# Loading the input by quarters and turning most of it between the products

## The chip, the cores and the metric

One Trainium2 chip, one NeuronCore. The metric is the time of one execution on the device in microseconds (us); a lower time is better. TensorE (PE) does matrix products and transposes, VectorE (DVE) and ScalarE (ACT) work on elements, GpSimd (POOL) builds small tables, SyncE (SP) issues nearly all of the loads.

## The reference

One block of a streaming encoder, 256 tokens by 2048 features in float32: a projection, two kinds of attention on 32 heads, an output projection with a layer norm, then a mixture of 32 experts in 4 groups with 2 experts for each token, and a second layer norm.

```python
proj = jnp.matmul(x, w_in[l])                    # x 256 x 2048, w_in 2048 x 4608
qa, ka, va, qb, kb, vb = jnp.split(proj, splits, axis=-1)
oa = chunked_relbias_attention(qa, ka, va, rel_bias_a[l])
ob = sliding_gqa_sinks(qb, kb, vb, t5_bias, sinks_b[l])
mixed = jnp.concatenate([rms_norm(oa, gain_a[l]), rms_norm(ob, gain_b[l])], axis=-1)
x = layer_norm(ALPHA * x + jnp.matmul(mixed, w_out[l]), ln1_g[l], ln1_b[l])
ffn = hier_moe(x, w_group[l], b_group[l], w_router[l], b_router[l], w_gate[l], w_up[l], w_down[l])
x = layer_norm(ALPHA * x + ffn, ln2_g[l], ln2_b[l])
```

## The kernel before, in words

The five engines run programs of their own, written out by hand, and meet at semaphores. Within an engine the instructions run in the order in which they stand.

**The projection.** `w_in` is cut into 9 units of 512 columns, and a unit into 4 parts (PARTS) of 4 chunks (PC) of 128 rows, so that a part is 128 partitions by 2048 elements, 1024 KB. There are 36 parts of `w_in` and 16 of `w_out`, and they pass through 6 places (PLACES) of a ring in SBUF. To keep the precision with the fast float32r products, each operand is split in two: ScalarE copies it to a rounded high half, VectorE subtracts that from the raw value in place, and TensorE does three products (lines 1295 to 1297, high by high, high by low, low by high). For a part these are `split_hi` (line 745) and `split_lo` (line 945); they run three parts ahead of the products (LEAD). A chunk of a unit takes 12 matmuls with 256 moving columns (units 0 to 3), and a unit 16 chunks, `kc` 0 to 15; chunks 0 to 3 read part 0, chunks 4 to 7 part 1, and so on.

**The input.** x must stand with its features on the partitions. `turn(n)` (line 1286) transposes two chunks of 128 features of both token tiles, four transposes into one bank of PSUM; n runs from 0 to 7, in banks 4 to 7 in turn. ScalarE copies the bank to the high half (`x_hi`, line 739), and VectorE makes the low half, in the columns of `x_sb` that the transposes have read (`x_lo`, line 937). TensorE does all eight turnings in front of the first product. The first four need the first half of x (`x_landed[0]`), the last four the second half, and turning n from 4 on waits until `x_lo` has emptied its bank (`xT_split`).

**Orders.** SP issues the first half of x, part 0, the second half of x, parts 1 to 3, then waits until POOL has built a small bias table (`ext_built`), stores that to DRAM (line 486) and goes on with part 4. From part 6 on each load waits until TensorE has read the part whose place it takes (`part_read`, line 489). ScalarE does `x_hi` 0 to 3, `split_hi(0)`, `x_hi` 4 to 7, `split_hi(1)` and `(2)`, then waits for the stored bias table (`ext_stored`, line 757) before it goes on with `split_hi(3)`. VectorE follows in the same order. Where the order of TensorE comes to chunk `kc` of unit 0 it waits for `xT_split`, and at the first chunk of a part for `part_split`.

The loads of the experts' weights (line 511) wait for the reads of `w_out` parts and then for the products that empty their places. TensorE's expert products are on lines 1573 and 1584.

Of the kernel before, what the change touches and what calls it, by code (L numbers as in the profile page):

```python
# [22 lines left out]
P = 128  # L23
# [3 lines left out]
D = 2048  # L27
KC = D // P
# [18 lines left out]
PLACES = 6  # L47
LEAD = 3
HOST = 6
EXPERT_HALVES = 6  # L50
PARTS = 4
PC = KC // PARTS
# [34 lines left out]
def build(nc, x, w_in, rel_bias_a, sinks_b, gain_a, gain_b, w_out, ln1_g, ln1_b, w_group, b_group,  # L87
          w_router, b_router, w_gate, w_up, w_down, ln2_g, ln2_b, t5_bias, out):
    f32 = mybir.dt.float32
# [3 lines left out]
    ALU = mybir.AluOpType  # L93
# [6 lines left out]
    with ctx:  # L100
# [3 lines left out]
        def sem(name):  # L104
            return ctx.enter_context(nc.semaphore(name))
# [15 lines left out]
        ident = sb("ident", [P, P])  # L121
# [84 lines left out]
        slot_no = reg_v[:, 4096:4352]  # L206
        slot_now = reg_v[:, 4352:4352 + BLOCK]

        x_landed = [sem(f"x_landed{k}") for k in range(2)]
        part_landed = [sem(f"part_landed{r}") for r in range(PLACES)]  # L210
        part_hi = sem("part_hi")
        part_split = sem("part_split")
# [151 lines left out]
        def raw_part(i):  # L364

            return ring[i % PLACES // 2][:, place_cols(i, False)]

        def lo_part(i):
            return ring_r[i % PLACES // 2][:, place_cols(i, False)]

        def hi_part(i):
            return ring_r[i % PLACES // 2][:, place_cols(i, True)]
# [100 lines left out]

        @block.sync
        def _(sp):
            def x_half(half):
                cols = slice(half * D // 2, (half + 1) * D // 2)
                sp.dma_start(x_sb[:, :, cols], x_v[:, :, cols]).then_inc(x_landed[half], 16)

            x_half(0)  # L480
            for i in range(ALL_PARTS):
                u, q = part_unit(i)
                src = (win_v if i < IN_PARTS else wout_v)[:, q * PC:(q + 1) * PC, u * 512:(u + 1) * 512]
                if i == PARTS:
                    sp.wait_ge(ext_built, 1)
                    sp.dma_start(ext_dram.ap().rearrange("(a h) n -> h a n", a=2), ext_sb).then_inc(ext_stored, 16)
                if i >= PLACES:
                    sp.wait_ge(part_read, i - PLACES + 1)
                sp.dma_start(raw_part(i).rearrange("p (c n) -> p c n", n=512), src).then_inc(part_landed[i % PLACES], 16)
                if i == 0:  # L490
                    x_half(1)
                if i == 3 * PARTS:
                    sp.dma_start(sinks[:, :], sinks_b.broadcast_to([P, HEADS_A])).then_inc(consts_landed, 16)
                    sp.dma_start(gain_rows[0:8, :], gain_a[0].rearrange("(c p) -> c p", p=P)).then_inc(consts_landed, 16)
                    sp.dma_start(gain_rows[8:16, :], gain_b[0].rearrange("(c p) -> c p", p=P)).then_inc(consts_landed, 16)
                    sp.dma_start(gain_rows[16:32, :], ln1_g[0].rearrange("(c p) -> c p", p=P)).then_inc(consts_landed, 16)
                    sp.dma_start(gain_rows[32:48, :], ln1_b[0].rearrange("(c p) -> c p", p=P)).then_inc(consts_landed, 16)
                    sp.dma_start(ln_cols[:, 0, :], ln1_g[0].rearrange("(p c) -> p c", c=KC)).then_inc(consts_landed, 16)
                    sp.dma_start(ln_cols[:, 1, :], ln1_b[0].rearrange("(p c) -> p c", c=KC)).then_inc(consts_landed, 16)
                    sp.dma_start(w_route[:, :, 0:GROUPS], w_group[0].rearrange("(c p) n -> p c n", p=P)  # L500
                                  ).then_inc(consts_landed, 16)
                    sp.dma_start(w_route[:, :, GROUPS:], w_router[0].rearrange("(c p) n -> p c n", p=P)
                                  ).then_inc(consts_landed, 16)
                    sp.dma_start(b_route[:, 0:GROUPS], b_group.broadcast_to([P, GROUPS])).then_inc(consts_landed, 16)
                    sp.dma_start(b_route[:, GROUPS:], b_router.rearrange("l g e -> l (g e)").broadcast_to([P, EXPERTS])
                                  ).then_inc(consts_landed, 16)
                if i == IN_PARTS + PLACES - 1:
                    sp.dma_start(x_sb, x_v).then_inc(x_again, 16)

            def expert_half(e, j):  # L510
                sp.dma_start(half_ring[half_place(e, j)], half_src[j][expert(e)]
                             ).then_inc(half_landed[half_place(e, j)], 16)

            half_read = (gate_begun, gate_filled, up_begun, up_filled, y_begun, y_filled)
            ends = None
            for e in range(EXPERTS):
                for j in range(EXPERT_HALVES):
                    k = e * EXPERT_HALVES + j
                    if k < 2 * SLOTS:
                        sp.wait_ge(part_read, (44, 44, 47, 48, 49, 50, 52, 52)[k])  # L520
                    elif k < HALVES:
                        sp.wait_ge(rowmax, HEADS)
                        sp.wait_ge(o_filled, PAIRS)
                    else:
                        before_e, before_j = divmod(k - HALVES, EXPERT_HALVES)
                        if k == HALVES:
                            sp.wait_ge(gained, TILES)
                            for which, row in enumerate((ln2_g, ln2_b)):
                                for q in range(QUARTERS):
                                    sp.dma_start(ln2_rows[q * BLOCK:(q + 1) * BLOCK, which, :],  # L530
                                                 row[:, q * QD:(q + 1) * QD].broadcast_to([BLOCK, QD])).then_inc(ln2_landed, 16)
                            sp.wait_ge(blocks_ready, 1)
                        if before_j == 0:
                            ends = sp.value_load(blocks[0:1, EXPERTS + before_e + 1:EXPERTS + before_e + 2], min_val=1, max_val=64)
                        sp.wait_ge(half_read[before_j], ends)
                    expert_half(e, j)

            for j in range(OUT_UNITS):  # L540
                cols = slice(j % 2 * D // 2, (j % 2 + 1) * D // 2)
                sp.wait_ge(y_final, j + 1)
                sp.dma_start(out_v[:, j // 2, cols], out_all[:, j // 2, cols]).then_inc(out_stored, 16)
            sp.wait_ge(out_stored, 16 * OUT_UNITS)
# [179 lines left out]
        def _(act):  # L724
            a = nc.scalar
# [10 lines left out]
            def x_hi(fills):  # L736
                for n in fills:
                    act.wait_ge(xT_filled, n + 1)
                    a.copy(xT_hi[:, 2 * n:2 * n + 2, :], ps[:, 4 + n % 4, :].rearrange("p (c n) -> p c n", n=SEQ)
                           ).then_inc(xT_hi_ready, 1)  # L740

            def split_hi(i):

                act.wait_ge(part_landed[i % PLACES], 16 * (i // PLACES + 1))
                a.copy(hi_part(i), raw_part(i)).then_inc(part_hi, 1)  # L745

            def evacuate(k):
# [1 line left out]
                proj_out(k, 0, lambda o, i, s: a.activation(o, i, ACT.Copy, scale=s)).then_inc(proj_act, 1)  # L749


            x_hi(range(KC // 4))
            split_hi(0)
            x_hi(range(KC // 4, KC // 2))
            for i in range(1, LEAD):
                split_hi(i)
            act.wait_ge(ext_stored, 16)

            def swap_keys():
# [158 lines left out]
        def _(dve):  # L918
# [22 lines left out]

            def split_lo(i):

                dve.wait_ge(part_hi, i + 1)
                v.tensor_tensor(lo_part(i), raw_part(i), hi_part(i).bitcast(f32), ALU.subtract).then_inc(part_split, 1)  # L945

            def evacuate(k):
# [64 lines left out]
                    if last:  # L1012
                        statistics(t)

            x_lo(range(KC // 4))
            split_lo(0)
            x_lo(range(KC // 4, KC // 2))
            for i in range(1, LEAD):
                split_lo(i)
            for i in range(ALL_PARTS):  # L1020
                if i % PARTS == 0 and 0 < i <= IN_PARTS:
                    if i == 3 * PARTS:
# [256 lines left out]
        def _(pe):  # L1279
# [16 lines left out]
                p.matmul(out_, fh, ml, start=False, stop=False)  # L1296
                return p.matmul(out_, fl, mh, start=False, stop=last)  # L1297

            pe.wait_ge(consts_made, 4)
            for n in range(KC // 2):  # L1300
                if n in (0, KC // 4):
                    pe.wait_ge(x_landed[n * 4 // KC], 16)
                if n >= 4:
                    pe.wait_ge(xT_split, n - 3)
                turn(n, x_sb, 4 + n % 4, xT_filled)


            def queries_keys(pair):
# [66 lines left out]
            for k in range(IN_UNITS):  # L1375
                unit = IN_ORDER[k]
                for kc in range(KC):
# [6 lines left out]
                    if i == HOST * PARTS + 1 and kc % PC == 0:  # L1384
                        pe.wait_ge(route_folded, 1)
                        p.matmul(ps[:, O_BANK, 128:128 + 2 * NR], ones[:, :], ln_sums[:, :, :].rearrange("p w n -> p (w n)"),
                                 start=True, stop=True).then_inc(route_spread, 1)
                    attention(i, kc % PC)
                    if k == 0 and kc % 2 == 0:
                        pe.wait_ge(xT_split, kc // 2 + 1)  # L1390
                    if kc % PC == 0:
                        pe.wait_ge(part_split, i + 1)
                    wh, wl = [w[:, kc % PC, :] for w in split_views(i)]

                    def x_by(t):
# [47 lines left out]
            def out_product(group, u, t, kc):  # L1443
# [16 lines left out]
                    else:  # L1460
                        pe.wait_ge(out_added, n - 7)
                pe.wait_ge(oT_split, kc + 1)
                pe.wait_ge(part_split, i + 1)
                wh, wl = [w[:, kc % PC, :] for w in split_views(i)]
                cols = slice(t * P, (t + 1) * P)
                return product(ps[:, OUT_BANKS[group][u][t], :], (oT_hi[kc][:, cols], oT_lo[kc][:, cols]), (wh, wl),
# [253 lines left out]
```

## Time and profile before

| what | us |
|---|---|
| median of three runs | 1319.59 |
| these runs | 1318.0, 1319.59, 1319.65 |
| the profiled execution, its own time | 1316.46 |
| span of its profile | 1314.8 |
| TensorE matmul busy | 1081.3 (82%) |
| VectorE, ScalarE, GpSimd busy | 580.6, 311.5, 167.7 |
| all DMA engines together | 471.43 MB, mean 359 GB/s |

The span is what lies between the first and the last instruction of the profile; 1.66 us of the execution's own time lie around it. A busy share is a mean over stages with different limits, so what an engine's share says about one stage is read from that stage.

### The profile page before, as it was taken

What the parts mean: (1) busy time and instruction counts of PE and PEld (TensorE: products, weight loads), DVE (VectorE), ACT (ScalarE), POOL (GpSimd) and SP (SyncE); (2) the same over time, 40 slices, a digit from 0 to 9 for tenths busy, and PEclk for the clock granted to TensorE, in tenths of its full rate; (3) what the DMA queues carried; (4) which work ended last, traced back from release to release, by engine and by line L of the source; (5) the groups of instructions that cost most, each with busy time, mean ns of one, the idle gap of its engine ahead of it and who ended that gap; (6) DMA issues with size and microseconds to landing.
All of it is one profiled execution on the core that took longest, in us unless ns stands there. A gap on an engine that the chain in (4) does not pass through costs nothing.

```text
span 1314.8 us, 21464 instructions
## 1 busy us (share of the span) xinstructions
PE 1081.3 (82%) x8213; PEld 594.2 (45%) x8213; DVE 580.6 (44%) x816; ACT 311.5 (24%) x525; POOL 167.7 (13%) x391
## 2 busy tenths in 40 slices
PE   7999999999989776668877976896667776668986
PEld 7998889777844222223322432242222222223442
DVE  5443555665365333224423543252223343224565
ACT  5433476884151000001100110111000100001122
POOL 2000023341021101000100111010000010000110
PEclk9999999999989888889988998898888898888998
DMA  9665554546889999999999999999999999998796
GB/s 353 177 202 187 184 169 161 208 145 236 348 320 429 428 427 428 427 428 428 426 428 429 426 426 429 427 427 428 428 428 426 428 429 428 425 429 365 313 427 287
DMA packets 63738, 471.43 MB, mean 359 GB/s; under 512 B 9396, under 2 KB 9492, under 8 KB 38704
## 3 DMA queue, kind: packets, MB, share of 16 engines
q1 hardware_dynamic: 61872, 464.42, 86.4%
q0 software_dynamic: 1232, 4.31, 0.9%
q10 hardware_dynamic: 560, 1.59, 0.4%
q8 instruction: 61, 1.00, 0.3%
q14 instruction: 13, 0.11, 0.0%
HBM read 467.78 MB, written 2.41 MB: 358 GB/s over the span
## 4 chain that ended last, share of the span: by engine, by line
DMA 50%; PE 45%; ACT 2%; DVE 2%; issue 1%; ACTq 0%; POOL 0%; DVEq 0%; POOLq 0%
DMA ring<-in_w_up 29%; DMA ring<-in_w_gate 22%; PE ps L1573 9%; PE ps L1295 8%; PE ps L1297 7%; PE ps L1296 7%; PE ps L1584 4%; PE ps L1533 2%; PE ps L1563 2%; PE ps L1556 1%; PE ps L1328 1%; PE ps L1336 1%; PE ps L1354 1%; PE ps L1539 1%; PE ps L1439 0%
## 5 line engine op out<-in xcount | busy, mean ns | idle before, releaser
L1573 PE MATMUL ps<-ring,reg_q 128*32 128x512 f32 x2144 | 315.3, 723 | 185.9 <-DMA ring<-in_w_gate 95.5
L1573 PEld LDWEIGHTS ps<-ring,reg_q 128*32 128x32 f32 x2144 | 76.0, 121 | 409.1 <-issue 245.6
L1164 DVE COPY reg_q<-ps 128x512 f32<-128x512 f32 x36 | 38.0, 1056 | 476.5 <-PE ps L1573 476.5
L945 DVE TENSOR_TENSOR ring_r<-ring,ring_r 128x2048 fp32r<-128x2048 f32 x52 | 119.2, 2306 | 44.8 <-ACT ring_r L745 44.7
L1295 PE MATMUL ps<-reg_t_r,ring_r 128*128 128x256 f32 x416 | 120.4, 290 | 1.4 <-DVE ring_r L945 1.4
L1296 PE MATMUL ps<-reg_x_r,ring_r 128*128 128x256 f32 x416 | 117.6, 283 | 0.0
L1297 PE MATMUL ps<-reg_t_r,ring_r 128*128 128x256 f32 x416 | 117.6, 283 | 0.0
L1584 PE MATMUL ps<-ring,work 128*32 128x512 f32 x1008 | 115.8, 595 | 1.1
L745 ACT CAST ring_r<-ring 128x2048 fp32r<-128x2048 f32 x52 | 98.1, 1902 | 32.1 <-DMA ring<-in_w_in 31.1
L663 POOL COPY pick_gate<-work 128x2 f32 x36 | 6.7, 187 | 695.3 <-PE ps L1619 693.8
L873 ACT COPY reg_q<-ps 128x512 f32<-128x512 f32 x36 | 37.8, 1049 | 230.0 <-PE ps L1573 230.0
L1295 PEld LDWEIGHTS ps<-reg_t_r,ring_r 128*128 128x128 f32 x416 | 79.5, 191 | 6.4 <-issue 6.3
L1186 DVE TENSOR_TENSOR reg_x<-ps,reg_x 128x2048 f32<-128x2048 f32 x36 | 82.1, 2282 | 0.0
L1168 DVE TENSOR_TENSOR reg_x<-ps,reg_x 128x2048 f32<-128x2048 f32 x36 | 81.9, 2275 | 0.2
L875 ACT ACTIVATE work<-ps 128x128 f32<-128x128 f32 x36 | 10.0, 278 | 297.2 <-PE ps L1563 297.2
L1296 PEld LDWEIGHTS ps<-reg_x_r,ring_r 128*128 128x128 f32 x416 | 79.7, 192 | 0.0
L1297 PEld LDWEIGHTS ps<-reg_t_r,ring_r 128*128 128x128 f32 x416 | 79.6, 191 | 0.0
L1563 PE MATMUL ps<-fold,reg_q 128*128 128x32 f32 x592 | 79.3, 278 | 0.0
L1563 PEld LDWEIGHTS ps<-fold,reg_q 128*128 128x128 f32 x592 | 72.1, 192 | 15.6 <-issue 15.6
L880 ACT ACTIVATE reg_q_r<-ps,small 128x512 fp32r<-128x512 f32 x36 | 24.7, 687 | 212.5 <-PE ps L1584 212.5
L1533 PE MATMUL ps<-reg_t,pick 128*32 128x512 f32 x608 | 73.9, 604 | 0.5 <-DVE blocks L1122 0.5
L1584 PEld LDWEIGHTS ps<-ring,work 128*32 128x32 f32 x1008 | 34.3, 109 | 57.8 <-issue 52.7
(266 smaller groups left out, 1394.8 us busy)
## 6 DMA issues: line engine op xcount, KB each, us to landing
ring<-in_w_gate SPq DMA_DIRECT2D x64, 2048.0 KB, 38.5
ring<-in_w_down SPq DMA_DIRECT2D x54, 2048.0 KB, 40.5
ring<-in_w_up SPq DMA_DIRECT2D x53, 2048.0 KB, 40.4
ring<-in_w_in SPq DMA_DIRECT2D x36, 1024.0 KB, 5.2
reg_v<-in_w_up SPq DMA_DIRECT2D x11, 2048.0 KB, 40.3
reg_v<-in_w_down SPq DMA_DIRECT2D x10, 2048.0 KB, 40.7
ring<-in_w_out SPq DMA_DIRECT2D x16, 1024.0 KB, 5.2
reg_v<-ext_dram POOLq DMA_DIRECT2D x8, 512.0 KB, 6.7
```

Of the source, the lines that this page charges most:

```text
L745: a.copy(hi_part(i), raw_part(i)).then_inc(part_hi, 1)
L945: v.tensor_tensor(lo_part(i), raw_part(i), hi_part(i).bitcast(f32), ALU.subtract).then_inc(part_split, 1)
L1164: v.tensor_copy(gu_turned[:, 1], ps[:, 1, :].rearrange("p (m c) -> p m c", c=FC)).then_inc(up_sb, 1)
L1168: v.tensor_tensor(acc[:, 0, :], ps[:, 4:8, :].rearrange("p j f -> p (j f)"), acc[:, 0, :], ALU.add).then_inc(sum_added, 1)
L1186: v.tensor_tensor(acc[:, 1, :], ps[:, 4:8, :].rearrange("p j f -> p (j f)"), acc[:, 1, :], ALU.add).then_inc(sum_added, 1)
L1295: p.matmul(out_, fh, mh, start=first, stop=False)
L1296: p.matmul(out_, fh, ml, start=False, stop=False)
L1297: return p.matmul(out_, fl, mh, start=False, stop=last)
L1533: ins = p.matmul(ps[q * BLOCK:(q + 1) * BLOCK, 2, :], pick[:, t, :], x1p_by_step[:, q], start=t == 0, stop=t == TILES - 1)
L1563: ins = p.matmul(ps[:, bank, c * BLOCK:(c + 1) * BLOCK], gu[:, m, c * P:(c + 1) * P], fold[:, :], start=True, stop=True)
L1573: ins = p.matmul(ps[q * BLOCK:(q + 1) * BLOCK, m, :], xeT[:, 2 * h + c, q * BLOCK:(q + 1) * BLOCK], w[:, c * 4 + q, :], start=h == 0 and c ...
L1584: ins = p.matmul(ps[j * BLOCK:(j + 1) * BLOCK, 1, :], hT[:, 2 * h + c, :], wd[:, c, j * 512:(j + 1) * 512], start=h == 0 and c == 0, stop= ...
```

## The change

x is loaded by quarters instead of halves, and part 0 by halves; the loads of x's quarters 1 to 3 stand behind parts 0, 1 and 2 on SP's queue. In front of the products TensorE now does 15 transposes of the identity matrix that nobody reads, the turnings 0 and 1, and 8 more unread transposes. The turnings 2 to 7 stand in pairs in front of the products of chunks 2, 5 and 7 of unit 0. The first unread transposes begin when the identity matrix is there (`consts_made` 1 instead of 4). Part 0 is split in four pieces of 512 columns, part 1 in two of 1024, with the semaphores `first_hi` and `first_split`; the counts of `part_hi` and `part_split` fall by two for it, and `part_loads` gives place 0 one load fewer. Parts from 2 on are split as before.

```diff
-            x_half(0)
+            x_quarter(0)
             for i in range(ALL_PARTS):
...
                 if i == 0:
-                    x_half(1)
+                    for j in range(2):
+                        these = slice(j * PC // 2, (j + 1) * PC // 2)
+                        sp.dma_start(place[:, these, :], src[:, these, :]).then_inc(first_landed[j], 16)
+                else:
+                    sp.dma_start(place, src).then_inc(part_landed[i % PLACES], 16)
+                if i < PARTS - 1:
+                    x_quarter(i + 1)
...
-            x_hi(range(KC // 4))
-            split_hi(0)
-            x_hi(range(KC // 4, KC // 2))
-            for i in range(1, LEAD):
-                split_hi(i)
+            def first_slice_hi(c):
+                if c % (PC // 2) == 0:
+                    act.wait_ge(first_landed[c // (PC // 2)], 16)
+                a.copy(slice_of(hi_part(0), c), slice_of(raw_part(0), c)).then_inc(first_hi, 1)
+
+            def second_halves_hi():
+                act.wait_ge(part_landed[1], 16)
+                for c in range(2):
+                    a.copy(half_of(hi_part(1), c), half_of(raw_part(1), c)).then_inc(first_hi, 1)
+
+            x_hi([0])
+            first_slice_hi(0)
+            x_hi([1])
+            for c in range(1, PC):
+                first_slice_hi(c)
+            x_hi([2, 3])
+            second_halves_hi()
+            split_hi(2)
+            x_hi([4, 5, 6, 7])
             act.wait_ge(ext_stored, 16)
...
-            pe.wait_ge(consts_made, 4)
-            for n in range(KC // 2):
-                if n in (0, KC // 4):
-                    pe.wait_ge(x_landed[n * 4 // KC], 16)
+            def turn_x(n):
+                if n % 2 == 0:
+                    pe.wait_ge(x_landed[n // 2], 16)
                 if n >= 4:
                     pe.wait_ge(xT_split, n - 3)
                 turn(n, x_sb, 4 + n % 4, xT_filled)
+
+            pe.wait_ge(consts_made, 1)
+            def keep_clock_up(bank, count):
+
+
+                for _ in range(count):
+                    p.transpose(ps[:, bank, 0:P], ident[:, :], ident[:, :])
+
+            keep_clock_up(4, 15)
+            turn_x(0)
+            turn_x(1)
+            keep_clock_up(6, 8)
+            pe.wait_ge(consts_made, 4)
...
+                    if kc in (2, 5, 7) and k == 0:
+                        for n in {2: (2, 3), 5: (4, 5), 7: (6, 7)}[kc]:
+                            turn_x(n)
                     if k == 0 and kc % 2 == 0:
                         pe.wait_ge(xT_split, kc // 2 + 1)
-                    if kc % PC == 0:
-                        pe.wait_ge(part_split, i + 1)
+                    if i == 0:
+                        pe.wait_ge(first_split, kc + 1)
+                    elif i == 1 and kc % 2 == 0:
+                        pe.wait_ge(first_split, PC + kc % PC // 2 + 1)
+                    elif i > 1 and kc % PC == 0:
+                        pe.wait_ge(part_split, i - 1)
```

VectorE's order changes as ScalarE's does (`x_lo`, `first_slice_lo`, `second_halves_lo`, `split_lo` in the same places).

## Rows read from the trace of the kernel before

**Rows 1.** The page: the span, and the chain that ended last by engine.

```profile
span 1314.8 us, 21464 instructions
...
DMA 50%; PE 45%; ACT 2%; DVE 2%; issue 1%; ACTq 0%; POOL 0%; DVEq 0%; POOLq 0%
```

**Rows 2.** The same chain in order of time, 0 to 30 us: start, length, what.

```profile
0.84 5.24 DMA reg_x<-in_x
...
9.91 0.59 ACT reg_t_r L739
10.50 1.81 ACT ring_r L745
12.33 2.30 DVE ring_r L945
14.63 0.14 issue
...
```

**Rows 3.** The timeline of all engines, 0 to 60 us: start, length, engine, instruction.

```profile
1.43 0.28 POOL L560 TENSOR_SCALAR_AFFINE_SELECT ident<-ident 128x128 f32<-128x128 f32 x1 [0.24 <-POOL ident L558]
...
6.22 3.65 PE L1286 MATMUL ps<-ident,reg_x 128*128 128x128 f32 x16 [6.22 <-DMA reg_x<-in_x]
...
7.35 0.59 ACT L739 CAST reg_t_r<-ps 128x512 fp32r<-128x512 f32 x1 [4.23 <-PE ps L1286]
7.97 0.69 DVE L937 TENSOR_TENSOR reg_x_r<-ps,reg_t_r 128x512 fp32r<-128x512 f32 x1 [5.37 <-ACT reg_t_r L739]
...
10.39 1.90 ACT L745 CAST ring_r<-ring 128x2048 fp32r<-128x2048 f32 x1
...
11.39 1.97 PE L1286 MATMUL ps<-ident,reg_x 128*128 128x128 f32 x16 [1.51 <-DMA reg_x<-in_x]
12.19 2.05 ACT L739 CAST reg_t_r<-ps 128x512 fp32r<-128x512 f32 x4
...
14.54 2.47 DVE L937 TENSOR_TENSOR reg_x_r<-ps,reg_t_r 128x512 fp32r<-128x512 f32 x4
...
16.81 1.91 ACT L745 CAST ring_r<-ring 128x2048 fp32r<-128x2048 f32 x1 [0.77 <-DMA ring<-in_w_in]
...
16.93 4.48 DVE L945 TENSOR_TENSOR ring_r<-ring,ring_r 128x2048 fp32r<-128x2048 f32 x2
...
19.71 1.91 ACT L745 CAST ring_r<-ring 128x2048 fp32r<-128x2048 f32 x1 [0.99 <-DMA ext_dram<-ring]
```

**Rows 4.** Busy time by stretch: the stretch, its length, busy us, clock, DMA.

```profile
6.10:9.90 3.80, 3.65 (x16) 3.28 (x16) 1.60 (x3) 1.76 (x3) 3.02 (x23) 1.00 1.06 417
...
14.75:26.05 11.30, 11.29 (x94) 11.30 (x95) 10.77 (x8) 7.03 (x4) 1.74 (x2) 1.00 1.05 388
```

**Rows 5.** The timeline of SP's queue, 0 to 60 us.

```profile
2.40 5.22 SPq L489 DMA_DIRECT2D ring<-in_w_in  x3
10.88 0.34 SPq L486 DMA_DIRECT2D ext_dram<-ring  x1
```

**Rows 6.** DMA issues, 0 to 70 us: KB each, us from issue to landing.

```profile
ring<-in_rel_bias_a ACTq DMA_DIRECT2D x1, 16.1 KB, 3.1
```

**Rows 7.** The timeline of TensorE around six transposes between products, 194 to 196 us.

```profile
194.87 0.82 PE L1336 MATMUL ps<-ident,work 128*128 128x128 f32 x6
195.44 0.36 PE L1295 MATMUL ps<-reg_t_r,ring_r 128*128 128x256 f32 x1
195.65 0.28 PE L1296 MATMUL ps<-reg_x_r,ring_r 128*128 128x256 f32 x1
```

**Rows 8.** The waits of SP's queue, 0 to 420 us: total us, times, longest.

```profile
SPq L489 <- PE ps L1297: 283.2, 45, 9.6
SPq L511 <- PE ps L1297: 39.1, 5, 15.6
SPq L511 <- PE ps L1584: 18.5, 4, 7.9
```

**Rows 9.** The waits of TensorE, 14.7 to 400 us, longest first.

```profile
PE ps L1328 <- DVE ring L976: 2.2, 2, 1.7
```

More of the change, by code:

```diff
@@ L207, in build @@
         slot_now = reg_v[:, 4352:4352 + BLOCK]
-        x_landed = [sem(f"x_landed{k}") for k in range(2)]
+        x_landed = [sem(f"x_landed{k}") for k in range(PARTS)]
+        first_landed = [sem(f"first_landed{k}") for k in range(2)]
+        first_hi = sem("first_hi")
+        first_split = sem("first_split")
         part_landed = [sem(f"part_landed{r}") for r in range(PLACES)]
@@ L366, in raw_part, with part_loads, slice_of, half_of @@
             return ring[i % PLACES // 2][:, place_cols(i, False)]
+        def part_loads(i):
+            return i // PLACES + (1 if i % PLACES else 0)
+        def slice_of(part, c):
+            return part[:, c * 512:(c + 1) * 512]
+        def half_of(part, c):
+            return part[:, c * 1024:(c + 1) * 1024]
         def lo_part(i):
@@ L475, in _, with x_quarter @@
         def _(sp):
-            def x_half(half):
-                cols = slice(half * D // 2, (half + 1) * D // 2)
-                sp.dma_start(x_sb[:, :, cols], x_v[:, :, cols]).then_inc(x_landed[half], 16)
-            x_half(0)
+            def x_quarter(q):
+                cols = slice(q * D // PARTS, (q + 1) * D // PARTS)
+                sp.dma_start(x_sb[:, :, cols], x_v[:, :, cols]).then_inc(x_landed[q], 16)
+            x_quarter(0)
             for i in range(ALL_PARTS):
@@ L488, in _ @@
                     sp.wait_ge(part_read, i - PLACES + 1)
-                sp.dma_start(raw_part(i).rearrange("p (c n) -> p c n", n=512), src).then_inc(part_landed[i % PLACES], 16)
+                place = raw_part(i).rearrange("p (c n) -> p c n", n=512)
                 if i == 0:
-                    x_half(1)
+                    for j in range(2):
[5 more added lines that the diff above has]
+                    x_quarter(i + 1)
                 if i == 3 * PARTS:
@@ L742, in split_hi @@
             def split_hi(i):
-                act.wait_ge(part_landed[i % PLACES], 16 * (i // PLACES + 1))
+                act.wait_ge(part_landed[i % PLACES], 16 * part_loads(i))
                 a.copy(hi_part(i), raw_part(i)).then_inc(part_hi, 1)
@@ L942, in split_lo @@
             def split_lo(i):
-                dve.wait_ge(part_hi, i + 1)
+                dve.wait_ge(part_hi, i - 1)
                 v.tensor_tensor(lo_part(i), raw_part(i), hi_part(i).bitcast(f32), ALU.subtract).then_inc(part_split, 1)
@@ L1013, in add_product, with first_slice_lo, second_halves_lo @@
                         statistics(t)
[L1015 to L1019, printed above, removed]
+            def first_slice_lo(c):
+                dve.wait_ge(first_hi, c + 1)
+                v.tensor_tensor(slice_of(lo_part(0), c), slice_of(raw_part(0), c), slice_of(hi_part(0), c).bitcast(f32),
+                                ALU.subtract).then_inc(first_split, 1)
+            def second_halves_lo():
+                for c in range(2):
+                    dve.wait_ge(first_hi, PC + c + 1)
+                    v.tensor_tensor(half_of(lo_part(1), c), half_of(raw_part(1), c), half_of(hi_part(1), c).bitcast(f32),
+                                    ALU.subtract).then_inc(first_split, 1)
+            x_lo([0])
+            first_slice_lo(0)
+            x_lo([1])
+            for c in range(1, PC):
+                first_slice_lo(c)
+            x_lo([2, 3])
+            second_halves_lo()
+            split_lo(2)
+            x_lo([4, 5, 6, 7])
             for i in range(ALL_PARTS):
@@ L1462, in out_product @@
                 pe.wait_ge(oT_split, kc + 1)
-                pe.wait_ge(part_split, i + 1)
+                pe.wait_ge(part_split, i - 1)
                 wh, wl = [w[:, kc % PC, :] for w in split_views(i)]
```

## The prediction, made before the changed kernel ran

> **What bounds the kernel now.** I read the page first: by engine the chain that ended last is half DMA and 45% TensorE [rows 1]. A change at the head can count only if the head is on that chain and if what follows hangs on it. So I then read the chain in order of time. It starts with the landing of x's first half at 0.84 + 5.24 = 6.08 us, goes through the turnings and ScalarE's copies, ScalarE's split of part 0, VectorE's split of it (12.33 to 14.63), and reaches the first product at 14.63 + 0.14 = 14.77 [rows 2]. From there TensorE stands nearly still nowhere: 14.75 to 26.05 is full, with 94 of the 96 matmuls of chunks 0 to 7 in the records. 11.30 us by 96 is 0.118 us for a matmul, 1.41 us for a chunk of 12, and chunk 8 starts at 26.05 [rows 4]. Up to 400 us the longest wait group of TensorE is 2.2 us [rows 9], on VectorE's work, which itself follows TensorE. The reader is to see that the projection is bound by TensorE, and that 14.77 us pass before it begins.
>
> What hangs on it: SP's loads wait 283.2 us, in 45 waits, for the products, and the first expert loads 39.1 us for them and 18.5 us for the first experts' products [rows 8]. None of these loads is issued at a time of its own. A shift of TensorE at chunk 8 therefore moves the later loads by as much, those of the DMA half of the chain too. The change is worth the shift of chunk 8, if nothing later takes it back.
>
> **Landings.** Two landings of the old order give the rate: the first load of 1024 KB landed at 6.08 [rows 2]; part 2, the fifth in the queue, released ScalarE at 16.81 [rows 3]. That is 10.73 us for four loads, 2.68 us each. In the new order (x quarter, part 0 in two halves, quarter, part 1, quarter, part 2, quarter, part 3) this line gives 4.74 for the first quarter, 6.08 and 7.42 for the halves of part 0, 8.76 for the second quarter, 11.44 for part 1, 12.78, 15.46 for part 2, 16.80 and 19.48. The first is extrapolated. It is bounded below by the 16 KB load, which took 3.1 us and so landed at about 3.94 [rows 6], and above by 6.08, if a quarter is no faster than a half. I take 4.74, since a half needs 2.1 us more than that small load, and a quarter should need half of this.
>
> **The new head.** The identity matrix is ready at 1.43 + 0.28 = 1.71 [rows 3]; TensorE starts 0.14 later, as after x's landing, at 1.85. The pace of a transpose has two values. The first 16 fed ScalarE every 2.56 / 3 = 0.853 us, 0.213 each (7.35 to 9.91) [rows 2, 3]; the next 16, from 11.39, took 1.97 with a drain of about 0.27, which is 0.113 each [rows 3]. The granted clock reads 1.00 in the first stretch as in the products [rows 4], so the level is read from the pace: I take these for the 1.2 and the 2.4 GHz level. What TensorE did before the rise was 16 transposes and nothing else; after an idle time of 1.5 us it was up. So half pace lasted from 6.22 to at least 9.87 and at most 11.39; the same stretch from 1.85 on ends at 5.5 to 7.0.
>
> Fifteen unread transposes at 0.213 end at 5.05, after the quarter has landed, so their price is at most 0.2 us. Turning 0 then runs at half pace. ScalarE starts 1.13 after a turning's first transpose (6.22 to 7.35) [rows 3], at 6.18, and ends at 6.77. In a row, 512 columns cost it 0.51 (four in 2.05) and VectorE 0.62 (four in 2.47) [rows 3]; a single piece lasts 0.59 and 0.69 to its end. VectorE starts 0.03 after ScalarE. The pieces of part 0 come from SBUF, not PSUM, which no row shows at that size: a quarter of a whole part would be 0.48 and 0.57 (1.90 and 2.30) [rows 2, 3]. I take the larger, as the fixed share of an instruction is not quartered. ScalarE: turning 0 at 6.18, piece 0 at 6.69. VectorE: low half of turning 0 at 6.80, piece 0 from 7.42 to 8.11. TensorE: chunk 0 at 8.25, instead of 14.77. That is **6.52 us earlier**. The eight unread transposes end by 8.45 even if all 31 run at half pace, so they cost 0 to 0.2; I take 0, as the rise should come before.
>
> Then VectorE paces the pieces: turning 1 at 8.04, piece 1 from 8.66 to 9.35, piece 2 to 9.97, piece 3 to 10.59. Chunk 0 ends at 9.66 and chunk 1 at 11.07, so neither waits. Four pieces cost ScalarE 2.04 in place of 1.80, and VectorE 2.48 in place of 2.24; that stays beside the products.
>
> **The moved turnings.** Six turnings are 24 transposes, now on TensorE's path. Six transposes between products took 0.57 to the next product (194.87 to 195.44), and the product after it came 0.21 later instead of 0.12: 0.66, or 0.11 each [rows 7]. A pair of turnings costs 0.88, three pairs **2.64 us**. Their quarters landed at 8.76, 12.78 and 16.80, the pairs start at 11.07, about 16.6 and 20.3, so these waits are free.
>
> **The wait for part 1.** Turning 2 starts at 11.07. At full pace ScalarE follows 0.68 later (1.13 less 3 x 0.10 and 0.15 of drain), at 11.75, takes turning 3 at 12.26 and begins the first half of part 1 at 12.77. Part 1 is there since 11.44. A half lies between 512 and 2048 columns: 0.59 + (1.90 - 0.59) / 3 = 1.03 for ScalarE, 0.69 + (2.30 - 0.69) / 3 = 1.23 for VectorE. So 13.80, and 15.06 for the low half; chunk 4 can start at 15.20. TensorE is there at 11.07 + 0.88 + 2.82 = 14.77. **0.43 us** are lost, between 0 and 0.8 if the pieces are a tenth shorter or ScalarE follows later. From there on: chunk 4, pair, chunks 5 and 6, pair, chunk 7, and chunk 8 at 15.20 + 5.64 + 1.76 = 22.60. Its inputs are ready: part 2's halves at about 19.8, turning 4's before 18.7, and ScalarE has `split_hi(2)` ahead of turnings 4 to 7, but nothing waits for them before chunk 8.
>
> **The sum.** 6.52 - 2.64 - 0.43 = **3.45 us**, and 26.05 - 22.60 is the same. The profiled execution goes from 1316.46 to 1313.0. That execution lies 3.13 below the median of the runs, 1319.59, so against the median I forecast **1316.1**. The other edits (`part_loads`, the shifted counts, the late wait for the rest of the constants) wait for the same events as before and cost nothing; the two more x loads and the one of part 0 take SP about 0.5 each in a queue that waits for POOL afterwards anyway.
>
> **Rivals.** 1. *The shift is smaller.* If the first quarter lands with the time of a half, at 6.08, turning 0 starts at 6.22 instead of 5.05 and the gain is 2.28. Or part 1 is late: ScalarE executes in order, and behind its wait for part 1 stand `split_hi(2)` and turnings 4 to 7; 1.3 us of slack, then each us counts whole. Gain 1.2 to 2.6, so 1317.0 to 1318.4.
>
> 2. *The clock doesn't rise in time.* If unread transposes of the identity do not raise it, or the idle time ahead of chunk 0 lets it fall, the products begin at 8.45 at half pace, and if that lasts as long as it did at x's first turnings, 3.65 to 5.17 us, half of it is lost: 1.8 to 2.6, and 0.2 for the later start. Gain 0.65 to 1.45: 1318.1 to 1318.9. Against it: 16 transposes raised it in this trace, and it lasted over 1.5 us of idle time; chunk 0 comes at most 1.4 us after the unread ones. For it: these turn a constant, and the trace has only turnings of x.
>
> The Trainium skill (TensorE: Matmul & The Clock Gate, Part 4: PE-mode transpose) states that the full clock does not engage for transposes, which do not count as busy in the same way; it would make this rival the outcome, near 1318.5. The trace differs: the pace went from 0.213 to 0.113 behind transposes alone [rows 3], and I go by that.
>
> 3. *The shift doesn't reach the end.* The same kernel took 1316.46 to 1319.65, a spread as large as the gain, so what follows the head varies by itself. If waits there take the shift back, 1319.6. Against it: [rows 8].
>
> 4. *Slower, by the stored bias table.* ScalarE's wait for it stands ahead of `split_hi(3)`, and was 0.99 us to 19.71 [rows 3]. Chunk 12 now comes at 28.24; with 0.14, VectorE's 2.30 and ScalarE's 1.93 the table must be stored by 23.87. SP issues the store behind part 3. The three loads ahead took SP 2.40 to 7.62, so the queue already held it back, and POOL then until 10.88 [rows 5]. With more loads and smaller rows the hold may last longer than POOL. Past 23.87 each us is lost whole: at 27.3 the gain is gone, past 30.0 the kernel is slower by 0.2%. The store would have to land 10 us later than before for 1 MB of the same bytes ahead of it; I give it little.
>
> **How the numbers follow.** 0.2%, 2.6 us here, is about what a measurement of this kernel can tell from no change. The forecast with its bounds (gain 2.7 to 4.4: the upper end if the clock is up at turning 0, 0.46, and chunk 4 doesn't wait, 0.43) has 0.62. Rival 1 has 0.12, rival 2 0.09, rival 3 0.11, rival 4 0.06. Faster is the forecast alone, 0.62; the same is rivals 1 to 3, 0.32; slower 0.06. The range reaches from 1315.2, the gain of 4.4, less 1.0 for the spread of the runs, to 1319.0, the end of rival 2, so that rivals 3 and 4 are left out, 0.17.
>
> **What would show it.** Right: the first transpose at about 1.85, the first product at 8.25 at a pace of 0.118, three breaks of 0.88 in the products, one wait of about 0.4 at chunk 4 that ends with VectorE's half piece, no other, and the second unit starting 3.45 us earlier than 14.77 + 22.6. Wrong: a pace of 0.235 in chunk 0, a first turning that waits for x past 5.05, a wait at chunk 12 that ends with the stored table, or a head that is early as forecast with an end that isn't. A span that is shorter by much more than chunk 8's shift would mean that the later stages changed too.

## The result and the profile after

The changed kernel took 1312.98 us (median of 5, 1310.99 to 1314.2); the kernel before, with the three known executions and two more, 1318.05 (median of 5, 1316.65 to 1319.65). The ratio is 0.9961, with a 95% interval of 0.9949 to 0.9973. It is faster, as forecast, but 1312.98 lies below the range of 1314.2 to 1319.0. The profiled execution went from 1316.46 to 1312.98, which is 3.48 less.

The page of the changed kernel: its span, its first row of busy time, and the chain that ended last by engine. They answer to [rows 1].

```profile
span 1311.3 us, 21523 instructions
...
PE 1092.1 (83%) x8236; PEld 600.2 (46%) x8236; DVE 581.1 (44%) x820; ACT 311.8 (24%) x529; POOL 168.0 (13%) x391
...
DMA 48%; PE 48%; ACT 2%; DVE 2%; issue 1%; ACTq 0%; POOL 0%; DVEq 0%; POOLq 0%
```

TensorE has 10.8 us more of busy time in a span that is 3.5 us shorter. A sum of busy time over all stages says nothing here; the chain in order of time does. The same chain as [rows 2], 0 to 30 us, of the changed kernel:

```profile
0.84 4.61 DMA reg_x<-in_x
5.49 1.13 PE ps L1334 x4
6.65 0.59 ACT reg_t_r L758
7.26 0.69 DVE reg_x_r L970
7.96 0.61 DVE ring_r L1050
8.56 0.14 issue
8.70 0.35 PE ps L1343
...
12.27 1.08 ACT reg_t_r L758 x2
13.35 0.95 ACT ring_r L779
14.33 1.24 DVE ring_r L1056
15.56 0.14 issue
15.70 0.35 PE ps L1343
```

L1343 to L1345 are the products (before 1295 to 1297), L1334 the turnings, L758 and L970 their halves, L1050 the pieces of part 0, L779 and L1056 the halves of part 1. The first product starts at 8.70 instead of 14.77, and the second restart, 15.70, is the wait for part 1. Between them lies the first moved pair, on TensorE's timeline:

```profile
1.77 3.46 PE L1359 MATMUL ps<-ident 128*128 128x128 f32 x15 [1.77 <-POOL ident L579]
...
7.04 1.04 PE L1359 MATMUL ps<-ident 128*128 128x128 f32 x8
...
11.64 1.03 PE L1334 MATMUL ps<-ident,reg_x 128*128 128x128 f32 x8
12.43 0.36 PE L1343 MATMUL ps<-reg_t_r,ring_r 128*128 128x256 f32 x1
12.63 0.28 PE L1344 MATMUL ps<-reg_x_r,ring_r 128*128 128x256 f32 x1
```

From 11.64 to the next product it is 0.79, and the product after that comes 0.20 later instead of 0.12: 0.87 for the pair. The pairs at 17.20 and 20.94 cost the same.

The loads came in more slowly at first. From 3.0 to 5.5 us the DMA engines were busy in both kernels, but moved 395 GB/s before and 284 after (columns as in [rows 4], the last is GB/s):

```profile
3.00:5.50 2.50, 0.00 (x0) 0.00 (x0) 0.00 (x0) 0.12 (x1) 0.00 (x0) 1.00 0.99 395
```

```profile
3.00:5.50 2.50, 2.24 (x12) 1.84 (x10) 0.00 (x0) 0.12 (x1) 0.00 (x0) 1.00 0.96 284
```

After that part 2 released ScalarE at 16.39:

```profile
16.39 1.91 ACT L764 CAST ring_r<-ring 128x2048 fp32r<-128x2048 f32 x1 [1.15 <-DMA ring<-in_w_in]
```

How far the shift carries is read by setting the same instruction of both traces side by side, here three long pieces of the chain. Before:

```profile
188.61 0.93 PE ps L1328 x8
...
380.51 9.59 PE ps L1573 x64
...
1301.21 3.67 PE ps L1584 x32
```

After (the same lines, now 1388, 1640 and 1651):

```profile
185.11 0.93 PE ps L1388 x8
...
376.87 9.72 PE ps L1640 x64
...
1297.73 3.67 PE ps L1651 x32
```

The shifts are 3.50, 3.64 and 3.48. Matmul for matmul it is 3.11 from chunk 8 to 188 us. There the kernel before waited 0.5 us for VectorE in front of the scores and the changed one did not, which adds 0.4. VectorE was late because ScalarE was: one issue of a copy by ScalarE (line 762 before, 795 after) took 1.00 us in the first trace and 0.61 in the second, and the work of both engines behind it moved by as much. ScalarE's timeline, before and after:

```profile
180.97 1.00 ACTq L762 DMA_DIRECT2D ring<-ring  x1
```

```profile
177.86 0.61 ACTq L795 DMA_DIRECT2D ring<-ring  x1
```

Among the experts the clock falls at other places in the two traces. Single matmuls there lie between 0.8 us later and 5.3 us earlier than before, and the shift then comes back. The span ends 3.5 earlier.

### The profile page after: what moved, and what is told of

The parts are those of the page before. It is cut to its first block, busy times and chain, and to the rows that moved or that the text cites. A ratio compares the mean times of both kernels' runs of the same rounds, so it can differ in the third digit from the quotient of the medians.

```text
span 1311.3 us, 21523 instructions
## 1 busy us (share of the span) xinstructions
PE 1092.1 (83%) x8236; PEld 600.2 (46%) x8236; DVE 581.1 (44%) x820; ACT 311.8 (24%) x529; POOL 168.0 (13%) x391
## 4 chain that ended last, share of the span: by engine, by line
DMA 48%; PE 48%; ACT 2%; DVE 2%; issue 1%; ACTq 0%; POOL 0%; DVEq 0%; POOLq 0%
DMA ring<-in_w_up 29%; DMA ring<-in_w_gate 18%; PE ps L1640 10%; PE ps L1343 8%; PE ps L1345 7%; PE ps L1344 7%; PE ps L1651 4%; PE ps L1600 2%; PE ps L1630 2%; PE ps L1623 1%; PE ps L1388 1%; PE ps L1396 1%; PE ps L1606 1%; PE ps L1414 1%; PE ps L1506 0%
## 5 line engine op out<-in xcount | busy, mean ns | idle before, releaser
L1640 PE MATMUL ps<-ring,reg_q 128*32 128x512 f32 x2144 | 320.5, 734 | 176.5 <-DMA ring<-in_w_up 88.2
L978 DVE TENSOR_TENSOR ring_r<-ring,ring_r 128x2048 fp32r<-128x2048 f32 x50 | 114.8, 2309 | 40.8 <-ACT ring_r L764 40.5
L1343 PE MATMUL ps<-reg_t_r,ring_r 128*128 128x256 f32 x416 | 120.7, 290 | 0.8 <-DVE ring_r L1050 0.6
L1345 PE MATMUL ps<-reg_t_r,ring_r 128*128 128x256 f32 x416 | 117.5, 283 | 0.0
L764 ACT CAST ring_r<-ring 128x2048 fp32r<-128x2048 f32 x50 | 94.2, 1902 | 28.3 <-DMA ring<-in_w_in 28.3
L1343 PEld LDWEIGHTS ps<-reg_t_r,ring_r 128*128 128x128 f32 x416 | 79.5, 191 | 5.9 <-issue 5.9
L1345 PEld LDWEIGHTS ps<-reg_t_r,ring_r 128*128 128x128 f32 x416 | 79.5, 191 | 0.0
L1600 PE MATMUL ps<-reg_t,pick 128*32 128x512 f32 x608 | 76.6, 623 | 0.5 <-DVE blocks L1170 0.5
```

What stands on the lines that cost most here:

```text
L1343: p.matmul(out_, fh, mh, start=first, stop=False)
L1600: ins = p.matmul(ps[q * BLOCK:(q + 1) * BLOCK, 2, :], pick[:, t, :], x1p_by_step[:, q], start=t == 0, stop=t == TILES - 1)
L1640: ins = p.matmul(ps[q * BLOCK:(q + 1) * BLOCK, m, :], xeT[:, 2 * h + c, q * BLOCK:(q + 1) * BLOCK], w[:, c * 4 + q, :], start=h == 0 and c ...
```

## The experiments

Three theories. **A**: the end gains what the head gains, and the rest of the 5.07 us between the medians is scatter. **B**: the kernel before usually loses more at its head than in the profiled execution. **C**: later stages gain by themselves.

**The kernel before again.** No edit.

> The kernel before, unchanged, against itself: how far two medians of one kernel lie apart, and whether its head is the same in another execution. Theory A (the end gains what the head gains, about 3.5 us; the 5.07 us between the medians is that and scatter): ratio 1.000 within 0.0013, first product again at 14.77 us within 0.2. Theory B (in most executions the head of the kernel before loses 1 to 2 us more than in its profiled one, as x's turnings run longer at half pace): first product between 15.3 and 16.5. Theory C (the later stages of the changed kernel are faster by themselves): as A here.

Its ratio to itself is 1.0005 (0.9996 to 1.0014), with medians of 1317.95 and 1316.93 (11 and 33 executions). TensorE's timeline of this other execution:

```profile
6.11 3.32 PE L1286 MATMUL ps<-ident,reg_x 128*128 128x128 f32 x16 [6.11 <-DMA reg_x<-in_x]
11.31 2.70 PE L1286 MATMUL ps<-ident,reg_x 128*128 128x128 f32 x16 [1.88 <-DMA reg_x<-in_x]
14.32 0.55 PE L1295 MATMUL ps<-reg_t_r,ring_r 128*128 128x256 f32 x1 [0.32 <-DVE ring_r L945]
14.67 0.41 PE L1296 MATMUL ps<-reg_x_r,ring_r 128*128 128x256 f32 x1
14.88 0.41 PE L1297 MATMUL ps<-reg_t_r,ring_r 128*128 128x256 f32 x1
```

The first 16 turning transposes ended at full pace, the second 16 fell back to half (granted clock 0.55 from 12.00 to 15.80), and the products began at 14.32, the first six with 0.21 between them instead of 0.12. The same kernel had its products at full pace from 14.77 in the first trace. From chunk 8 on this execution is 0.23 behind the first one. So B is right that the head differs between executions and wrong in size, and A's 14.77 within 0.2 did not hold either. The end lies 3.2 us behind: 1.2 by 1280 us, and 2.1 more in the last 35 us, where the clock fell once more.

**The changed kernel 60 unread transposes later.**

```diff
-            keep_clock_up(4, 15)
+            keep_clock_up(4, 75)
```

> The changed kernel with 75 unread transposes at its start instead of 15, so that its whole stream begins later and nothing else differs. At about 0.21 us to 6.8 us and 0.113 from there they end at 12.6; first product at 15.3 instead of 8.70, 6.6 us later. Theory A: the time is 6.6 us above the changed kernel's, about 1319.6, ratio to before 1.001 (0.9997 to 1.0025). Theory C (the gain beyond the head's comes from where the stream lies in time): off that by more than 1.5 us. Theory B: as A.

```profile
1.76 10.57 PE L1359 MATMUL ps<-ident 128*128 128x128 f32 x75 [1.76 <-POOL ident L579]
12.17 1.04 PE L1334 MATMUL ps<-ident,reg_x 128*128 128x128 f32 x8
...
14.86 0.36 PE L1343 MATMUL ps<-reg_t_r,ring_r 128*128 128x256 f32 x1 [0.78 <-DVE ring_r L1050]
```

The first product is 6.16 later (forecast were 6.6), the stream from chunk 8 on 6.19, and the spans of the profiles differ by 6.3 (1317.6 and 1311.3). The time is 1319.42 (11 executions), the ratio to before 1.0018 (1.0009 to 1.0027), 2.4 us. By its stream it stands 6.19 - 3.11 = 3.08 behind the kernel before, inside the interval of 1.2 to 3.6. A shift of the head reaches the end about whole, and a gain that comes from where the stream lies in time does not show. The interval would still hold 1.5 us that later stages gain wherever the stream lies; the pooled times further down speak against that.

**The pace alone.** The kernel before with unread transposes.

```diff
+            pe.wait_ge(consts_made, 1)
+            for _ in range(20):
+                p.transpose(ps[:, 4, 0:P], ident[:, :], ident[:, :])
             pe.wait_ge(consts_made, 4)
             for n in range(KC // 2):
```

> The kernel before with 20 unread transposes ahead of its turnings, and nothing else of the change: the worth of the pace alone. Theory A: turnings 0 to 3 at full pace, ScalarE done with them at 9.0 instead of 10.5, first product at 13.3 instead of 14.77; 1.5 us less, ratio 0.9989 (0.998 to 1.000). Theory B: 2.5 to 3.5 us less, 0.9975, since the kernel before usually loses more there. Theory C: the first product earlier by 1.5 and the end by something else.

```profile
1.77 4.53 PE L1301 MATMUL ps<-ident 128*128 128x128 f32 x20 [1.77 <-POOL ident L560]
6.25 2.06 PE L1286 MATMUL ps<-ident,reg_x 128*128 128x128 f32 x16
...
13.36 0.35 PE L1295 MATMUL ps<-reg_t_r,ring_r 128*128 128x256 f32 x1
```

x's first turnings take 2.06 instead of 3.65 [rows 3], and the first product comes at 13.36, 1.4 earlier; forecast were 1.5. The time is 1316.15 (11 executions) beside 1316.93, ratio 0.9995 (0.9986 to 1.0004), which holds a gain of 1.4 us and also none; the 2.5 to 3.5 of B lie outside. In the profiled execution 1.74 of shift at 366 us were 0.3 at 380: the clock fell at 365 in the middle of the routing.

**The changed kernel without unread transposes.**

```diff
-            keep_clock_up(4, 15)
...
-            keep_clock_up(6, 8)
```

> The changed kernel without its 23 unread transposes. Theory A: turnings 0 and 1 from 5.4 at half pace, first product at 8.5, products at half pace until the clock is up, somewhere between 10 and 14, which costs 0.8 to 2.6 us: 1313.8 to 1315.6 beside 1318.05, ratio 0.9968 to 0.9982. If the turnings and products raise the clock as early as the unread transposes do, nothing is lost and the ratio stays at 0.996. Theory B: as A, with more scatter between the runs.

TensorE's busy time by stretch (columns as in [rows 4]):

```profile
8.80:15.00 6.20, 6.18 (x29) 6.20 (x30) 2.28 (x4) 1.11 (x3) 3.44 (x17) 1.00 1.05 390
15.00:22.00 7.00, 6.84 (x58) 6.67 (x57) 5.70 (x5) 5.86 (x7) 0.66 (x1) 1.00 1.05 390
```

The first product starts at 8.82, but 29 matmuls take 6.18 us, 0.213 each: half pace until 15. The stream is 2.88 behind the changed kernel from then on, more than the 0.8 to 2.6 that I gave it, and 0.23 ahead of the kernel before. The time is 1317.53 (11 executions), ratio 1.0002 (0.9993 to 1.0011). So in the streams of these executions the new order is worth 0.2 us at half pace, the pace 1.4 with the old order, and both together 3.1.

**The changed kernel again, twice.** No edit.

> The changed kernel again, with more executions. Theory A (the end gains what the head gains, 3.1 to 3.5 us, and the 5.07 us of the first comparison holds scatter): ratio to before 0.9974 (0.9966 to 0.9982). Theory C (a gain beyond the head's): 0.996 again. The head as before: first product at 8.7, chunk 8 about 3.1 us before the old kernel's.

> The changed kernel a third time, to pool its times. Theory A (the end gains what the head gains, 3.1 to 3.6 us by the traces so far): ratio to before 0.9974 (0.9964 to 0.9984). Theory C (about 1.5 us more, from later stages): 0.9961 or less.

1313.41 (9 executions), ratio 0.9971 (0.9958 to 0.9985), and 1313.94 (11), ratio 0.9978 (0.9969 to 0.9988). First products at 8.40 and 8.50; the clock rose within turning 0 in these, and their streams lie 3.40 and 3.30 ahead of the kernel before. Pooled over all comparisons here, the kernel before has a mean of 1317.57 (72 executions, without the 11 of the first experiment) and the changed one of 1313.82 (25). They are 3.7 us apart, by their scatter 3.0 to 4.4. That is A: the shift of the stream, 3.1 to 3.4, and the 0.4 near 188 us add up to it, and the 5.07 of the first comparison holds about 1.3 of scatter.

The 0.4 does not need the new order. ScalarE's issue took 0.60 to 0.61 us, and TensorE did not wait there, in all nine traces with unread transposes, the old order with 20 of them among these. It took 1.00, 1.32 and 0.70, with waits of 0.5, 0.8 and 0.2, in the three without: both traces of the kernel before and the changed kernel without unread transposes. Why it does is open; the three issues also lie within half a microsecond of each other in time, at 180.7 to 181.2.

**Part 1 whole.**

```diff
-                for c in range(2):
-                    a.copy(half_of(hi_part(1), c), half_of(raw_part(1), c)).then_inc(first_hi, 1)
+                a.copy(hi_part(1), raw_part(1)).then_inc(first_hi, 2)
```

VectorE's halves likewise.

> The changed kernel with part 1 split whole by both engines, one part of the change undone. By the prediction's way of counting, ScalarE's 1.90 in place of 1.03 and VectorE's 2.29 in place of 1.22 stand ahead of chunk 4: it starts 1.9 us later, at 17.6 instead of 15.70, and the projection ends 1.9 later. If chunk 4 waits for something else, less.

The longest wait of TensorE, and its busy time behind it:

```profile
PE ps L1340 <- DVE ring_r L1054: 2.2, 1, 2.2
```

```profile
15.00:18.00 3.00, 0.84 (x7) 0.67 (x7) 2.29 (x1) 1.56 (x2) 0.00 (x0) 1.00 1.05 386
18.00:21.50 3.50, 3.50 (x18) 3.50 (x19) 2.29 (x1) 0.69 (x2) 0.00 (x0) 0.51 1.05 395
```

The wait grew from 0.2 to 2.2, near the 1.9 expected, and then the granted clock was 0.51 for 3.5 us, in which 18 matmuls ran. The stream lost 2.0 by the wait and 1.6 by the clock. This is one execution, of 1318.72 us.

**Without the last 8 unread transposes.**

```diff
-            keep_clock_up(6, 8)
```

> The changed kernel without the 8 unread transposes behind turning 1, with the 15 ahead. If the idle time of 1.6 us before the first product lets the clock fall: products at 0.235 for some us, chunk 8 up to 2.6 us later. If the first 15 are what counts: first product at 8.7 at 0.118, nothing lost.

```profile
8.69 0.36 PE L1343 MATMUL ps<-reg_t_r,ring_r 128*128 128x256 f32 x1 [1.24 <-DVE ring_r L1050]
8.88 0.28 PE L1344 MATMUL ps<-reg_x_r,ring_r 128*128 128x256 f32 x1
9.00 0.28 PE L1345 MATMUL ps<-reg_t_r,ring_r 128*128 128x256 f32 x1
```

Full pace after 1.24 us of idle time, and the stream is within 0.03 us of the changed kernel's up to 245 us. The 8 did nothing in this execution, which took 1315.02 us; one execution can't say that they never do.

**High by high first.** In chunks 0 to 7 of unit 0 the twelve products stand in another order, and each four wait for their own operands.

```diff
+                    if i < 2:
...
+                        for w, x_, ready, count in ((wh, xh, (xT_hi_ready, first_hi), True), (wh, xl, (xT_split, None), False),
+                                                    (wl, xh, (None, first_split), False)):
...
+                            for half in range(2):
+                                for j in range(2):
...
+                                    ins = p.matmul(tiles(ps[:, IN_BANKS[k][half], j * SEQ:(j + 1) * SEQ]), w[:, cols], x_,
+                                                   start=count and kc == 0 and j == 0, stop=False)
...
```

> The changed kernel with the products of chunks 0 to 7 of unit 0 in another order: the four of high by high first, which wait only for ScalarE's halves, then those with x's low half, then those with the weight's. If VectorE's low halves are what the first product waits for (ScalarE has piece 0 at 7.75, VectorE at 8.55): first product at 7.9 instead of 8.7, no wait in front of chunk 1, none of 0.16 at chunk 4; the projection 0.8 to 1.0 us earlier, ratio to the run of the changed kernel beside it 0.9993. If the first product waits for ScalarE or the landing: no change.

> The high-by-high order again, beside the changed kernel on the same chip. Its projection ran 1.3 us earlier in the trace, and lost 1.6 at a fall of the clock near 252 us that other executions do not show. If that fall is chance, the median lies 1.0 to 1.3 us below the changed kernel's, ratio to before about 0.0009 lower. If the earlier stream brings the fall with it, no difference, and the trace shows the fall again.

The second of the two, TensorE's timeline:

```profile
7.64 0.71 PE L1465 MATMUL ps<-reg_t_r,ring_r 128*128 128x256 f32 x4
8.19 0.64 PE L1465 MATMUL ps<-reg_x_r,ring_r 128*128 128x256 f32 x4
...
10.58 1.03 PE L1334 MATMUL ps<-ident,reg_x 128*128 128x128 f32 x8
```

First products at 7.73 and 7.64 and no wait at chunk 4; the streams are 1.32 and 1.42 ahead of the first trace of the changed kernel, 1.0 and 1.2 ahead of the one run beside each. VectorE's low halves were what the first product waited for. The first of the two lost its lead near 252 us, at a wait that the changed kernel has too (1.7 us, line 1388). The stretch behind it, first in that execution, then in the second:

```profile
251.50:255.50 4.00, 4.00 (x11) 3.12 (x11) 3.41 (x9) 4.00 (x12) 1.03 (x2) 0.57 0.45 174
```

```profile
251.50:255.50 4.00, 4.00 (x22) 2.85 (x21) 3.40 (x9) 4.00 (x12) 0.91 (x2) 1.00 0.45 171
```

The same 1.6 went at the same wait in the single executions of the two experiments above, which have the usual order, so the expectation is wrong that no other execution shows it. Without the last 8 unread transposes the stretch reads:

```profile
251.50:255.50 4.00, 3.71 (x16) 2.87 (x17) 2.40 (x10) 4.00 (x10) 2.01 (x3) 0.74 0.71 255
```

All twelve traces have the wait of 1.7, and three of them the fall. It is not tied to the order. The medians are 1313.28 (10 executions) beside 1313.41, and 1312.59 (7) beside 1313.94; the ratios to before 0.9964 (0.9954 to 0.9975) and 0.9964 (0.9951 to 0.9978). Both lean the way of the trace, but the intervals overlap those of the changed kernel, so a gain of 1 us at the end is not shown.

## Why the prediction was wrong, and where it held

- **The base: this put the time outside the range.** The sum said 3.45 and I took it from 1319.59, the median of three. The profiled execution pointed to 1313.0, and the profiled one of the changed kernel took 1312.98. With 72 executions the kernel before has a mean of 1317.57; three had given 2.0 too much. From 1317.57 the same sum gives 1314.1, and the same low end 1312.2, with the measured time inside. The 1.0 that I allowed for the spread at the low end was less than the spread that stood in the four times shown, 3.2. The first five executions of the changed kernel were low by another 0.8.
- **The first quarter's landing was mis-sized.** Forecast 4.74, measured 0.84 + 4.61 = 5.45. Half the bytes saved 0.63 us of 5.24. The line was as wrong for the later loads: its pace held, 2.7 us for 1024 KB, but each landed 0.8 to 0.9 later than forecast, part 1 at 12.3 instead of 11.44 and part 2, which ScalarE waited for, at 16.4 instead of 15.46. Between 3.0 and 5.5 us the loads came in at 284 GB/s instead of 395. Only the first load's delay reached TensorE. Turning 0 started at 5.49 instead of 5.05, and the first product at 8.70 instead of 8.25. Start to product took 3.21 (forecast 3.20). So the start is worth 6.07 (forecast 6.52).
- **A chunk was mis-sized a little.** I took 11.30 us for 96 matmuls and thought that two of them had no record. The stretch holds 94 because it ends two matmuls before chunk 8. The spacing of the products is 0.120, 1.44 a chunk, and chunk 8 starts at 26.34 and 23.24, not 26.05 and 22.60. Both kernels have it, so the gain stands.
- **The moved turnings** cost 0.87 a pair, forecast 0.88. Their inputs had landed in time, though 0.8 to 0.9 later than forecast.
- **The wait for part 1** was 0.4 to the next product's place, forecast 0.43, and it ended with VectorE's half piece, as forecast. What I missed is that behind the wait it replaces the clock can fall too (part 1 whole, one execution: 2.0 by the wait and 1.6 by the clock).
- **The sum**: 6.07 - 2.61 - 0.40 = 3.06, and 3.11 measured, against 3.45. The 0.4 gained near 188 us was in no step, and it hides the 0.4 that the head fell short: that the profiled executions differ by 3.48 and the sum said 3.45 is luck.
- **The clock.** Rival 2 did not come about, but its price was too low: 2.88 instead of 2.0 to 2.8. The Trainium skill (TensorE: Matmul & The Clock Gate, Part 4: PE-mode transpose) has transposes not engage the full clock; here, behind 20 unread ones on the kernel before, x's turnings ran at 0.11 from the third transpose on, and of the 75 unread ones the last 53 did, with nothing but transposes ahead of them. So for these float32 transposes the measurement decides against it.
- **The shift reaches the end**, within what scatter lets one see: streams from 3.08 behind to 4.53 ahead of the kernel before, and each of the later time intervals holds its own stream's shift. The first comparison's interval, 3.6 to 6.7 us, lies just above the 3.5 by which its two spans differ.
- **The stored bias table** took back nothing: SP's store was issued at 12.39 instead of 10.88, as POOL's 29 small copies took 5.64 us instead of 3.68, but the table was stored at 20.6, ahead of the 23.87 of rival 4, and chunk 12 did not wait.

Left open: why ScalarE's issue near 181 us takes longer in some traces, why the first loads come in more slowly, and whether the clock's falls in the routing and the last expert can be moved. The quarters, the pieces of part 0 and the moved turnings were not undone one by one, so how the earlier start divides among them is read from the chain and not tested.

## What to carry to other kernels

Where one engine is full from its first instruction on, what stands in front of it is worth its whole length, and it is read from the chain in order of time, step by step, not from busy shares. Warm the clock in time that is idle anyway: the earlier start was worth 0.2 us at half pace and 3.1 with it. Take a forecast from the executions as a whole, and let the range be as wide as the times of one unchanged kernel are apart.

## What the runs showed of the hardware that I had not expected

- The granted clock fell at different places in different executions of one kernel: in one of two traces of the kernel before its first six products ran at 0.21 us each (granted 0.55 from 12.00 to 15.80), in the other at 0.12. The two ends differed by 3.2 us.
- A wait of 2.2 us in an otherwise full stream of products was followed by 3.5 us at a granted clock of 0.51, in one execution. A wait of 1.7 us that all twelve traces have, at about 250 to 260 us, was followed by such a fall in three of them, for 1.6 us each.
- The first loads get shorter by much less than their size: 16 KB (ScalarE's queue) landed 3.1 us after issue, and on SP's queue 512 KB after 4.61 and 1024 KB after 5.24.
- Issuing one and the same copy took ScalarE 0.60 to 0.61 us in nine traces and 0.70 to 1.32 in three. In these three the delay went on through VectorE, and TensorE waited 0.2 to 0.8 us.
